# An encoder layer on eight cores: the order of VectorE's work in a gated recurrence, and the place of its product with the gate branch

**Profiler page.** How to read it: one execution, slowest core, us unless ns; L and a number is a source line. 1 busy time by engine, 2 the same in 40 slices (tenths; PEclk the granted TensorE clock), 3 DMA queues, 4 the chain that set the end, 5 groups by cost and what they waited for, 6 DMA issues and landing times.

```text
span 1526.7 us, 20752 instructions; the slowest of 8 cores (1519.4 to 1526.7 us)
## 1 busy us (share of the span) xinstructions
PE 1306.9 (86%) x6208; PEld 528.2 (35%) x6208; DVE 651.5 (43%) x870; ACT 979.6 (64%) x1243; POOL 279.0 (18%) x315
## 2 busy tenths in 40 slices
PE   2799788746267778999999899999889999999995
PEld 1355443212012222333333333333333333344442
DVE  1588474688852223323123532312443322264316
ACT  4445644787899998776657777655778776534204
POOL 1455344111002201100111210001220001130014
PEclk9899899877589999999999999999999999999998
DMA  7624238999910060222321142422204232336441
GB/s 186 122 36 63 43 42 97 111 111 111 114 25 1 1 193 21 93 89 83 110 84 55 56 145 104 145 84 85 78 32 146 83 138 84 111 111 200 152 152 56
DMA packets 45160, 143.07 MB, mean 94 GB/s; under 512 B 13440, under 2 KB 22784, under 8 KB 34176
## 3 DMA queue, kind: packets, MB, share of 16 engines
q1 hardware_dynamic: 32480, 110.29, 21.1%
q0 software_dynamic: 12576, 31.46, 17.3%
HBM read 164.81 MB, written 29.36 MB: 127 GB/s over the span
## 4 chain that ended last, share of the span: by engine, by line
PE 65%; ACT 14%; DVE 8%; issue 8%; DMA 3%; POOL 1%; DVEq 0%; ACTq 0%; SPq 0%; POOLq 0%
PE ps L605 65%; ACT PT L905 8%; DMA xT<-xT 2%; ACT lr L905 1%; ACT L912 1%; DVE HF L1364 1%; DVE H L1195 1%; ACT la L905 1%; ACT li L905 1%; DVE li L1189 1%; POOL wbf L517 1%; DVE li L1195 1%; DMA wsq<-w_in 1%; DVE dg L1192 0%; DVE gz L1189 0%
## 5 line engine op out<-in xcount | busy, mean ns | idle before, releaser
L905 ACT ACTIVATE PT<-ps,misc 128x1024 bf16<-128x1024 f32 x512 | 538.0, 1112 | 116.4 <-PE ps L605 116.0
L605 PE MATMUL ps<-PT,VX 128*128 128x512 bf16 x1024 | 272.4, 389 | 7.1 <-DVE y L1399 7.1
L605 PE MATMUL ps<-QT,KT 64*128 64x512 bf16 x1024 | 173.3, 389 | 73.3 <-ACT PT L905 66.7
L605 PE MATMUL ps<-AT,ring 128*128 128x512 bf16 x1024 | 234.7, 382 | 0.0
L605 PE MATMUL ps<-hb,ring 128*128 128x512 bf16 x960 | 223.2, 379 | 1.0 <-DVE gz L1189 1.0
L1189 DVE TENSOR_TENSOR AT<-rl 128x512 bf16<-128x512 f32 x128 | 88.1, 690 | 229.2 <-ACT rl L905 229.2
L1189 DVE TENSOR_TENSOR gz<-ps,rr 128x512 f32<-128x512 f32 x64 | 44.3, 691 | 286.8 <-PE ps L605 284.7
L435 POOL TENSOR_TENSOR sqh<-H 128x512 bf16<-128x512 f32 x72 | 74.8, 1039 | 405.8 <-DVE H L1189 329.9
L605 PEld LDWEIGHTS ps<-AT,ring 128*128 128x128 bf16 x1024 | 100.9, 99 | 123.0 <-issue 3.9
L905 ACT ACTIVATE rl<-ps 128x512 f32<-128x512 f32 x128 | 76.3, 596 | 103.4 <-PE ps L605 98.8
L605 PEld LDWEIGHTS ps<-PT,VX 128*128 128x128 bf16 x1024 | 80.4, 98 | 164.9 <-issue 106.3
(11 more groups left out here) (124 smaller groups left out, 1373.8 us busy)
## 6 DMA issues: line engine op xcount, KB each, us to landing
ring<-wbf SPq DMA_DIRECT2D x80, 1024.0 KB, 4.8
wbf<-wst POOLq DMA_DIRECT2D x20, 1024.0 KB, 102.6
xT<-xT POOLq DMA_DIRECT2D x8, 1024.0 KB, 11.7
H<-xT SPq DMA_DIRECT2D x4, 2048.0 KB, 12.5
out<-H SPq DMA_DIRECT2D x24, 256.0 KB, 7.8
wsq<-w_in SPq DMA_DIRECT2D x8, 384.0 KB, 8.2
wsf<-w_in SPq DMA_DIRECT2D x8, 256.0 KB, 7.9
wsg<-w_in SPq DMA_DIRECT2D x8, 256.0 KB, 8.7
```

Of the source, the lines that this page charges most:

```text
L605: return e.matmul(out, lhsT=lhsT, rhs=rhs, start=start, stop=stop)
L905: return e.activation(out=out, in_=in_, func=func, **kw)
```

**Starting point.**

| | before |
|---|---|
| median of 3 runs | 1529.06 us |
| the profiled execution's own time | 1528.26 us |
| its span, slowest core (all cores: 1519.4 to 1526.7) | 1526.7 us |
| PE busy | 1306.9 us (86%) |
| ACT busy | 979.6 us (64%) |
| DVE busy | 651.5 us (43%) |
| POOL busy | 279.0 us (18%) |
| chain that ended last: PE, ACT, DVE, issue, DMA | 65%, 14%, 8%, 8%, 3% |

**Computes.**

```python
z = rms_norm(h, mix_norm) @ w_in                     # columns: q, k, v, xr, xg
y_attn = block_attention(q, k, v)
xc = depthwise_conv4(xr) + conv_b
# for each of two directions e:
r = sigmoid(xc @ wa[e] + ba[e]);  i = sigmoid(xc @ wx[e] + bx[e])
log_a = LRU_C * r * log_sigmoid(lam[e]);  a = exp(log_a)
u = sqrt(-expm1(2 * log_a)) * (i * xc)
h_fwd = scan(a[0], u[0])                             # h[t] = a[t] * h[t-1] + u[t]
h_bwd = scan(a[1], u[1], reverse=True)
y_lru = (h_fwd + h_bwd) * gelu(xg)
h = h + concat(rms_norm(y_attn), rms_norm(y_lru)) @ w_out
# then the MLP, the gated embedding and the final norm
```

**Change tried.**

- `of_batch` hands out the same work of a batch (four muls, four scans) in another order over the four gates: mul 0, mul 1, scan 0, mul 2, scan 1 behind the first gmul; mul 3 behind the second; scan 2 and scan 3 behind the third; nothing behind the fourth.
- The forward scan's sum with the reverse one is written straight to `YLF`, where it went to `HB` in place. VectorE's wait for its own sum goes with that.
- The eight products with `GX` are taken out of the scans and stand behind the last batch, in place in `YLF`, ahead of VectorE's part of attention. They count on a new semaphore `s_yg`, and the readers of `YLF` on VectorE and GpSimd wait for that one.

```diff
--- before.py
+++ after.py
@@ -337,7 +337,7 @@
         sem("s_dg"), sem("s_gelu"), sem("s_xcb"), sem("s_aa"), sem("s_mul"), sem("s_sqt"), sem("s_scan"), sem("s_yl"),
         sem("s_ylq"), sem("s_rl"), sem("s_yln"))
 
-    s_rp, s_ra, s_rd = sem("s_rp"), sem("s_ra"), sem("s_rd")
+    s_rp, s_ra, s_rd, s_yg = sem("s_rp"), sem("s_ra"), sem("s_rd"), sem("s_yg")
 
     d_cv = [sem(f"d_cv{i}") for i in range(20)]
     d_ring, d_hx, d_pb, d_out = [sem(f"d_ring{i}") for i in range(N_RING)], [sem(f"d_hx{i}") for i in range(2)], sem("d_pb"), sem("d_out")
@@ -529,7 +529,7 @@
             def lssq(tb):
                 if tb == 0:
 
-                    e.wait_ge(s_yl, 8)
+                    e.wait_ge(s_yg, 8)
                 if tb >= 2:
                     e.wait_ge(s_fp, USE["lssq", tb - 2] + 1)
                 for cc in range(4):
@@ -1365,18 +1365,16 @@
                                      op1=ALU.add).then_inc(s_scan, 1)
                 if d == 0:
                     if p == 0:
-                        e.wait_ge(s_gelu, cc + 1)
 
                         e.wait_ge(s_rp, STEP["conv", cc * 4 + 3] + 1)
                     lo, hi = p * 1024, p * 1024 + 1024
                     e.wait_ge(s_scan, g + 1)
-                    sync(tt(HB.c(lo, hi), hf.full(), HB.c(lo, hi), ALU.add))
-                    tt(YLF[cc].c(lo, hi), HB.c(lo, hi), GX[cc].c(lo, hi), ALU.mult).then_inc(s_yl, 1)
+                    tt(YLF[cc].c(lo, hi), hf.full(), HB.c(lo, hi), ALU.add).then_inc(s_yl, 1)
 
             def of_batch(b, k):
 
                 g = ROOTS * b
-                for do, i in (((mul, 0), (mul, 1), (scan, 0)), ((mul, 2), (scan, 1)), ((mul, 3), (scan, 2)), ((scan, 3),))[k]:
+                for do, i in (((mul, 0), (mul, 1), (scan, 0), (mul, 2), (scan, 1)), ((mul, 3),), ((scan, 2), (scan, 3)), ())[k]:
                     do(g + i)
 
             conv(0)
@@ -1391,6 +1389,13 @@
             for k in range(ROOTS):
                 of_batch(24 // ROOTS - 1, k)
 
+            e.wait_ge(s_gelu, 4)
+            e.wait_ge(s_yl, 8)
+            for p in range(2):
+                for cc in range(4):
+                    lo, hi = p * 1024, p * 1024 + 1024
+                    tt(YLF[cc].c(lo, hi), YLF[cc].c(lo, hi), GX[cc].c(lo, hi), ALU.mult).then_inc(s_yg, 1)
+
 
             def sums_out(u):
 
```

**After the run.** New time over old: 0.9894, so faster.

The changed kernel takes 0.9894 of the time before, 95% interval [0.9871, 0.9917]: 16.2 us less (12.7 to 19.7), taken of the 1528.72 us that is the median of the kernel before over 4 runs. The profiled execution is the fastest of them, 1508.77 us, with a span of 1507.2 us.

A forecast was written before the change was run, and what follows sets the result against it. The recurrence was taken as bound by VectorE and ScalarE, which wait for each other. Products, 7.4 us, and order, 6 to 8, summed to about 13 us: 1529 - 13 = 1516 us, 8 times in 10 between 1507 and 1526.

The forecast's parts named there:

- The products, 7.4 us: In the recurrence: six products of 1.226 us leave the stretch before attention's first exp, 7.4 us, and six small waits with them.
- The order, 6 to 8 us: In the recurrence's batches: mul 2 and scan 1 fill VectorE's wait for the tanh after the roots, 6 to 8 us.
- Most of ScalarE's 21.8 us behind scans goes, less what comes back through later evacuations.: In the recurrence: earlier scans remove most of ScalarE's 21.8 us of waits, less later convolution evacuations that TensorE needs.
- The strongest way to the other side: In five batches: work put ahead delays gmul and evacuation by some 4 us each, about 1542 us; chance of slower 0.06.
- Gates 10 to 13 find their buffers free.: In each pattern of the recurrence: scans come earlier, so these gates find buffers free; part of ScalarE's 21.8 us.
- The new place of the products: In attention's first units: all eight products run where VectorE has room, nobody reads them before slot 20; costs nothing.
- What follows attention's start shifts as a whole.: From attention's start on: nothing depends on the recurrence's inside, so it all shifts by the 13 us, 1529 to 1516 us.

**Why the prediction was right.**

**The main cause.** The change takes 16.9 us out of the recurrence (156.1 us from the first square-root table load to attention's first exp before, 139.2 after, means of eight cores), and the kernel is 16.2 us faster (ratio 0.9894 [0.9871, 0.9917], which is 12.7 to 19.7 us; the medians are 1528.72 and 1514.99 us). The roots are taken for four gates at a time (a batch). The recurrence is a loop of waits between ScalarE, which may not start gate g until scan g - 6 has freed its buffers, and VectorE, which waited for a tanh after each batch of roots before it took that scan up. With a root product and a scan put into that wait, ScalarE's waits for scans fell from 21.8 to 0.3 us; the new order alone did that, and took 9.1 us out of the recurrence. The products with the gate branch, which stood in VectorE's way there, are the other part. ScalarE is busy 129.3 of 165.0 us before and 129.2 of 150.3 after: its idle time is what went, 35.7 to 21.0 us.

**The size: 13 us forecast, 16.9 measured in the stretch and 16.2 in the time.** The stretch is that of the main cause, up to attention's first exp. The forecast was 1516 us, the range 1507 to 1526. In the time 13 us lie within the interval of 12.7 to 19.7, so that only the stretch shows the forecast as too small. Two terms were summed as if they were independent.

- *The products, 7.4 us.* Taken out alone, with the direct sums, they gave 5.4 us of the stretch and only 2.3 us of the time (ratio 0.9985 [0.9975, 0.9996]): in the old order VectorE's wait for the tanh grew from 16.7 to 19.3 us. On top of the new order they gave 7.7 us of the stretch (147.0 to 139.2), close to the forecast.
- *The order, 6 to 8 us.* This is the term that was sized too small. Alone it gave 9.1 us of the stretch and 6.6 us of the time (0.9957 [0.9942, 0.9972]); on top of the products 11.5 us (150.7 to 139.2).
- *They don't add.* One by one they give 14.5 us of the stretch, together 16.9. The forecast had put both into one sum, without asking what each is worth when the other is there. The waits say where the difference lies: ScalarE's waits for TensorE on core 0 are 2.4 us before, 17.1 with the new order alone, 4.0 with the products alone moved, and 12.8 with both. Without the products in between, the new order delays the convolution's evacuations less: in the second batch of core 1 the evacuation starts 10.8 us behind the load of the tanh table with the order alone, and 8.1 us behind it with both. In the time the gap is wider, 8.9 us one by one and 16.2 together; the part of it that lies outside the stretch is not explained by any run (see the last paragraph of this section).
- *The range owes something to luck.* That parts and whole differ, by 2.4 us in the stretch and 7.3 in the time, was not in the forecast; a range 19 us wide took it in.

**"Most of ScalarE's 21.8 us behind scans goes, less what comes back through later evacuations."** So it was forecast, and both halves are right. In the stretch of core 1 (150.25 us, begun 9 us ahead of the first load) the account is: waits for scans 21.8 to 0.3, squares' waits for VectorE 7.7 to 1.3, waits for TensorE's gates 6.2 to 19.3. That is 21.5 + 6.4 - 13.1 = 14.8 us, and the stretch is 14.75 us shorter (165.00 to 150.25). The other cores came to 16.7 to 17.7 us; on core 0, with 17.7, the new waits for TensorE are 10.4 us instead of 13.1.

**The strongest way to the other side was real, and outweighed.** It said that the work put ahead would hold back the convolution's evacuation and so TensorE's next gates, by 4 us in each of five batches, 20 us in all. Such waits did come, 13.1 us of them on core 1; what the rival left out is the 27.9 us of other waits of ScalarE that went with the same move. With the order alone, the second batch (from the second change to the square-root table to the third, core 0), where two forward scans bring their sums and products along, was indeed 0.9 us longer (29.9 to 30.8 us), behind one wait of 3.6 us for TensorE. The first and the fourth were 3.6 and 4.4 us shorter. Taking the products out is what turned the second batch too, to 27.5 us.

**"Gates 10 to 13 find their buffers free."** The forecast was that scans come earlier, so that the gates that waited for them no longer do. The front of the new order is enough for it: with the last scan of each batch left where it was, behind the fourth gmul, the stretch was 138.6 us, the whole change's within a microsecond (ratio 0.9905 [0.9884, 0.9926]). How much of it is due to the third product of the roots and the second scan, put ahead of the second gmul, and how much to the fourth product, which also stands one place further ahead, was not separated.

**The new place of the products costs nothing that the time shows.** Computed twice there, 9.2 us more of VectorE, the kernel kept its time (0.9893 [0.9876, 0.9911]). The mean span of all cores was 1507.6 us, against 1505.2 with the products computed once, so a return of some 2 of the 9.2 us isn't excluded. GpSimd, the first to read the result, came to it 23 us after the eight products of the changed kernel had ended (452.7 against 429.9 us).

**"What follows attention's start shifts as a whole."** True on the mean and not for each core. From the first exp to a core's end it is 1096.2 us before and 1095.7 after (means of the eight cores of one execution each), but single cores lie between 1092.8 and 1099.6 in both. So a few microseconds of the time are not the recurrence's. With the new order alone this rest came out at 1097.6 us, with the products alone moved at 1097.3, with the last scans left in place at 1098.3, and with the products computed twice at 1097.9: the whole change's profiled execution has the shortest, and it was also the fastest of three. In the other two a single core ended last, at 1513.6 and 1513.2 us with a mean granted clock of 0.946 and 0.948, when no other core took over 1507.8. Part of the gap between the parts and the whole in the time lies here; what sets a core's rest was not tried.

**What to carry to other kernels.**

Where two engines release each other in a loop, list each engine's waits by who ends them, and move work of the late engine into its own wait if that work is what the other one waits for: here a new order of the same work, whose front (a root product and a scan ahead of one multiply-add) was enough, was worth 9.1 us of the recurrence, more than the 7.4 us of work that was taken away. The worth of taking work away hangs on the order: the same products were worth 5.4 us of the recurrence in the old one and 7.7 us in the new. Before such a move, price what is pushed back and what is freed, both: here 13.1 us of new waits for TensorE stood against 27.9 us of old ones that went.

**What the runs showed of the hardware.**

**TensorE's clock in attention's first units differs between cores that run the same program.** In the windows below ScalarE is busy 7.2 to 9.9 of 10 us and TensorE 5.6 to 8.5. The granted clock leaves its upper level (1.00, 2.4 GHz) for pieces of it, at places that depend on the core. Core 3 of the changed kernel, windows of 10 us (busy time of PE, PEld, DVE, ACT and POOL, then PE's clock):

```profile
460.00:470.00 10.00, 6.99 (x34) 2.20 (x32) 2.74 (x4) 9.88 (x12) 3.63 (x4) 1.00 0.00 0
...
480.00:490.00 10.00, 5.95 (x30) 1.71 (x27) 4.87 (x7) 8.89 (x12) 0.00 (x0) 1.00 0.01 2
490.00:500.00 10.00, 8.52 (x35) 2.44 (x36) 3.32 (x5) 8.96 (x10) 6.43 (x7) 0.83 0.00 1
...
520.00:530.00 10.00, 5.63 (x29) 1.74 (x26) 5.59 (x8) 9.23 (x11) 0.00 (x0) 1.00 0.32 69
```

and core 5 of the same execution:

```profile
460.00:470.00 10.00, 8.41 (x35) 2.47 (x36) 1.19 (x2) 9.04 (x10) 0.00 (x0) 0.83 0.00 0
...
480.00:490.00 10.00, 7.39 (x30) 1.96 (x28) 5.75 (x8) 8.18 (x10) 1.15 (x2) 0.83 0.01 2
...
520.00:530.00 10.00, 7.68 (x26) 1.79 (x25) 5.46 (x7) 7.21 (x8) 0.58 (x1) 0.68 0.92 290
```

Core 3 needed 1093.0 us from its first exp to its end, core 5 1099.5, and in core 5's lowest window ScalarE is busy less (7.21 of 10 us against 9.23), though more transfers run in it too (DMA share 0.92 against 0.32). Core 5 began attention 5.4 us earlier (407.15 us against 412.51), so windows of the same time hold work that is shifted by as much. That these pieces make the whole difference was not tried. The three runs of the changed kernel that the ratio counts spread over 6.4 us, twelve of the kernel before over 3.3.

**A scan beside GpSimd's cast takes 3.13 us, not 2.34.** GpSimd casts each evacuated convolution. A cast takes 1.04 us while VectorE is idle (at 254.33 us, for one). In the kernel before, core 1, both it and the scan are stretched here:

```profile
287.21 1.22 DVE L1189 TENSOR_TENSOR li<-li,lr 128x1024 f32<-128x1024 f32 x1
...
287.48 1.84 POOL L527 CAST xcb<-xc 128x1024 bf16<-128x1024 f32 x1 [16.35 <-DVE xc L1192]
...
288.34 3.13 DVE L1364 TENSOR_TENSOR_SCAN HF<-la,HF,li 128x1024 f32<-128x1024 f32 x1
```

The Trainium skill, page "SBUF — State Buffer", section "Who interferes with whom", says that a VectorE instruction with two SBUF inputs contends with a GpSimd instruction that reads SBUF, and that the first to issue holds the pair of SBUF ports that the two engines share for its whole length. By that rule the cast waited for the product and the scan for the cast, and the trace agrees: the product ends at 288.43 us, the cast 0.89 us behind it at 289.32, and the scan 2.15 us behind the cast. With the new order such casts fall beside other instructions: the gmul at 313.04 us takes 2.06 us, where their median is 1.22, and no scan takes over 2.9. From just ahead of the first square-root table load to the first exp, the scans' sum fell by 3.7 us, and those of the gmuls and of the root products rose by 2.2 and 0.6, so VectorE's busy time lost 0.9 us by it. Since the scans are what ScalarE waited for, their 3.7 us may count for more than that sum; no run separates this from the effect of the order.
